# Second-half convolution and head gates of batches 1 to 3 as pairs of seven block products, and a larger planning margin for the heads of batch 0

**Trace summary.** The page is one execution under the profiler, slowest core; times in us unless marked ns, Lnnn a source line. Parts: engine busy times, 40 slices in busy tenths (PEclk is TensorE's granted clock), DMA queues, the critical chain, the costliest instruction groups (busy, mean ns, idle before and its releaser), DMA issues.

```text
span 2880.2 us, 55212 instructions; the slowest of 8 cores (2862.6 to 2880.2 us)
## 1 busy us (share of the span) xinstructions
PE 2780.3 (97%) x15546; PEld 1470.2 (51%) x15788; DVE 2000.3 (69%) x2999; ACT 1484.5 (52%) x2810; POOL 1031.0 (36%) x1394
## 2 busy tenths in 40 slices
PE   6998899999999999999999999999999999999998
PEld 4565544444466654444456664444446665444443
DVE  5897855675778954567579885456767887556665
ACT  6766544334577633433558753343465774243243
POOL 4667542231525520233244442123233553112212
PEclk9999999999999999999999999999999999999999
DMA  9999975775833332575573333358565334245444
GB/s 240 208 213 185 164 168 161 210 218 147 221 91 82 79 103 69 153 217 177 154 221 74 71 85 102 95 165 241 146 174 163 79 83 110 64 126 155 128 147 161
DMA packets 364264, 420.99 MB, mean 146 GB/s; under 512 B 212272, under 2 KB 244016, under 8 KB 363968
## 3 DMA queue, kind: packets, MB, share of 16 engines
q1 hardware_dynamic: 355040, 400.47, 50.6%
q0 software_dynamic: 8928, 16.98, 4.5%
HBM read 324.65 MB, written 65.60 MB: 135 GB/s over the span
## 4 chain that ended last, share of the span: by engine, by line
PE 71%; DMA 7%; DVE 7%; issue 6%; SPq 4%; POOL 3%; ACT 1%; DVEq 0%; POOLq 0%; ACTq 0%
PE ps L750 31%; PE ps L967 25%; PE ps L979 7%; PE ps L850 4%; SPq L1832 2%; DMA sb_onT<-sb_ON 1%; DMA wst<-sb_OS 1%; DVE sb_CS L1384 1%; DVE sb_ON L1384 1%; DMA sb_W<-wst 1%; POOL sb_stat L1607 1%; SPq L1822 1%; DMA sb_W<-w_all 1%; DMA sb_onT<-x 1%; DVE sb_GR L1108 1%
## 5 line engine op out<-in xcount | busy, mean ns | idle before, releaser
L750 PE MATMUL ps<-sb_uT,sb_W 128*128 128x512 bf16 (+2 forms) x6512 | 1368.2, 363 | 19.2 <-DMA sb_W<-wsc 4.3
L750 PEld LDWEIGHTS ps<-sb_uT,sb_W 128*128 128x128 bf16 x6656 | 642.4, 98 | 665.2 <-issue 27.5
L1677 POOL TENSOR_TENSOR sb_GR<-sb_CS 128x512 bf16<-128x512 f32 x128 | 163.5, 1280 | 648.9 <-DVE sb_CS L1384 648.9
L1668 POOL TENSOR_TENSOR sb_CS<-sb_CS 128x512 f32<-128x512 f32 x128 | 168.8, 1323 | 265.5 <-DVE sb_CS L1384 219.8
L967 PE MATMUL ps<-sb_GR,sb_W 128*128 128x512 bf16 x1056 | 262.0, 379 | 1.4 <-ACT sb_CS L1290 0.6
L1384 DVE SCALAR_TENSOR_TENSOR sb_CS<-sb_CS,sb_convw 128x512 f32<-128x512 bf16 x256 | 229.7, 909 | 33.4 <-ACT sb_CS L1276 22.9
L850 PE MATMUL ps<-sb_W,sb_uT 128*128 128x256 bf16 x2048 | 236.8, 273 | 1.0 <-ACT sb_AT L1202 0.9
L979 PE MATMUL ps<-sb_GR 128*128 128x512 bf16 x997 | 228.7, 381 | 4.3 <-POOL sb_GR L1677 2.4
L850 PEld LDWEIGHTS ps<-sb_W,sb_uT 128*128 128x128 bf16 x2048 | 197.3, 98 | 30.5 <-issue 5.2
L1607 POOL TENSOR_TENSOR sb_stat<-sb_stat,sb_cst 128x2 f32<-128x2 f32 (+2 forms) x257 | 197.7, 769 | 39.0 <-POOL sb_stat L1603 1.1
L1276 ACT ACTIVATE sb_CS<-sb_CS,sb_convw 128x512 f32<-128x512 bf16 x128 | 91.6, 720 | 220.7 <-DVE sb_ycT L1559 196.9
(11 more groups left out here) (191 smaller groups left out, 4363.1 us busy)
## 6 DMA issues: line engine op xcount, KB each, us to landing
sb_W<-wsc SPq DMA_DIRECT2D x272, 256.0 KB, 3.0
sb_W<-wst SPq DMA_DIRECT2D x128, 512.0 KB, 3.6
sb_W<-wst SPq DMA_DIRECT2D x128, 384.0 KB, 3.9
sb_onT<-x SPq DMA_DIRECT2D x50, 512.0 KB, 6.6
sb_GR<-x SPq DMA_DIRECT2D x40, 512.0 KB, 6.4
sb_OS<-w_pairs SPq DMA_DIRECT2D x32, 512.0 KB, 6.6
y<-sb_GR SPq DMA_DIRECT2D x32, 512.0 KB, 3.9
sb_ycT<-x SPq DMA_DIRECT2D x32, 512.0 KB, 7.0
```

What stands on the lines that cost most here:

```text
L750: last = e.matmul(out, lhsT=w_ap(key, k * 128, 128), rhs=uT(k, t, n), start=k == 0, stop=k == 7)
L1668: e.tensor_tensor(out=tcb(n), in0=tcb(n), in1=szb(n), op=ALU.mult).then_inc(*sig(*u))
L1677: e.tensor_tensor(out=mT(2 * p + i, s * 512, 512), in0=acc(0, i, s), in1=acc(2, i, s), op=ALU.add).then_inc(*sig(*u))
```

**Old kernel.**

- runs, us: 3167.72, 2883.58, 2895.64
- median, us: 2895.64
- profiled execution, time: 2881.7 us
- its slowest core, span: 2880.2 us (cores 2862.6 to 2880.2)
- TensorE matmul busy: 2780.3 us (97%), 15546 instructions
- VectorE busy: 2000.3 us (69%)
- ScalarE busy: 1484.5 us (52%)
- GpSimd busy: 1031.0 us (36%)
- mean granted TensorE clock, all cores: 0.995 to 0.997
- chain that ended last, by engine: PE 71%, DMA 7%, DVE 7%, issue 6%

**Computes.**

```python
def hybrid_layer(h, ...):
    u = rms_norm(h, g_pre)
    proj = jnp.einsum('bld,dn->bln', u, w_in)                # (B, L, N_IN)
    (c_b, c_c, c_x, c_z, q, k, v, r, lr_f, lr_b, m_a, m_b) = jnp.split(proj, split_idx, axis=-1)

    # mixer A: B * conv3(C * x), widened by SiLU gate
    y_conv = c_b * short_conv_centred(c_c * c_x, conv_w) * jax.nn.silu(c_z)
    p_conv = jnp.einsum('blc,cd->bld', y_conv, w_out_c)

    # mixer B: bidirectional gated linear attention over q, k, v; 4 heads, chunked
    o = o_f + o_b
    o = rms_norm(o, gla_g).reshape(bn, L, DV)
    y_gla = o * jax.nn.silu(r)
    p_gla = jnp.einsum('blc,cd->bld', y_gla, w_out_g)

    merged = jax.nn.sigmoid(m_a) * p_conv + jax.nn.sigmoid(m_b) * p_gla
    out = jnp.einsum('bld,de->ble', merged, w_out)
    return h + rms_norm(out, g_post)
```

**Change tried.** In batches 1 to 3 the second half's projections cb and z of j = 2 to 6, and the head gates r of the second half (quarters 2 and 3) of all eight j, are computed in nine pairs: two blocks of 128 output columns by two blocks of 512 tokens, each with two halves of the 1024 inputs, as seven block products of 4 matmuls each (units pg m1 to m7) where there were eight. The token sums of the second half (tu) serve these too, and are made earlier and in other buffers. For each pair GpSimd makes four weight sums (ws), ScalarE copies three partial results out of PSUM (gs), VectorE adds three (gf), and the gating of the convolution is done in two steps (zp, yp) in place of zm and cbm. The r units of quarters 2 and 3 thereby move from the heads stage and the first s6 into the second half's stage. In batch 0 the scheduler adds 1.6 us instead of 0.6 us to the estimated ends of operands that TensorE's units g, S, P, Pb and O take from other engines; this changes the order only. Some smaller moves: an activation that loads ScalarE's table first (mtab), another order of the first constants, and the squares of t7 written to the output's buffer.

```diff
...
+MARGIN_B0 = 1.6
...
+                margin = MARGIN_B0 if u[0] in ("g", "S", "P", "Pb", "O") and u[1] == 0 else MARGIN
                 if e == "pe" and any(self.engine[w] in ("act", "dve", "pool") for w in after[u]):
-                    t = max([t] + [end[w] + MARGIN for w in after[u] if self.engine[w] in ("act", "dve", "pool")])
+                    t = max([t] + [end[w] + margin for w in after[u] if self.engine[w] in ("act", "dve", "pool")])
...
-        if what == "u":
+        if what == "u" and not (b and hh):
             return at("GR", 32 * KB + "T1 T2 T3 T4".split().index(n) * 4096 + c * 1024, m)
-        region = "AT" if what == "y" else "OS" if b or hh else "GR"
-        return at(region, "T1 T2 T4".split().index(n) * 4096 + c * 1024, m)
+        if n == "T3":
+            return at("SB", (c - 2) * 1024, m) if c >= 2 else at("TB", c * 1024, m)
+        off = "T1 T2 T4".split().index(n) * 4096 + c * 1024
+        if what == "o":
+            return at("GR", off + (32 * KB if hh else 0), m) if b or not hh else at("OS", off, m)
+        return at("OS" if what == "u" else "AT", off, m)
...
+    PAIRS = [("z", 2), ("r", 0), ("z", 3), ("r", 1), ("z", 4), ("r", 2), ("z", 5), ("r", 3), ("z", 6)]
+
+    def paired(b, hh, j):
+        return b > 0 and hh == 1 and 2 <= j < 7
+
+    def conv_out(b, hh, j, n):
+        return "yp" if paired(b, hh, j) else "cbm", b, hh, j, n
+
+    def part_use(b, x, i, s):
+
+        what, j = PAIRS[x]
+        if what == "z":
+            return ("zs", b, 1, j, s) if i else ("zp", b, 1, j, s)
+        return "rsl", b, 2 * j + i, 2 + s
+
+    def part_buf(i, s):
+
+        return at("ON" if i else "KT" if s else "TF", 0, 512, F32)
+
+    def part_of(kind, j, n):
+
+        if kind == "r":
+            return PAIRS.index(("r", j // 2)), j % 2, n - 2
+        return PAIRS.index(("z", j)), int(kind == "z"), n
+
+    def pair_w(x, part):
+
+        return at("W2", x % 2 * 7168 + part * 1024, 512)
...
+            elif kind == "pg":
+                b, x, m = a
+                part, what = {"m1": (0, "B11"), "m2": (1, "B21"), "m5": (2, "T1"), "m6": (5, "T2"), "m7": (4, "T3"),
+                              "m4": (3, "T4"), "m3": (6, "B22")}[m]
+                q.wait_ge(*done(*w_load(("p", b, x))))
+                if m in ("m5", "m6", "m7", "m3"):
+                    q.wait_ge(*done("ws", b, x, ("m7", "m5", "m6", "m3").index(m)))
+                if m == "m6":
+                    q.wait_ge(*done("gs", b, x, 0, 0))
+                elif m == "m7":
+                    q.wait_ge(*done("gs", b, x, 0, 1))
+                elif m == "m4":
+                    q.wait_ge(*done("gs", b, x, 1, 1))
+                elif m == "m3":
+                    q.wait_ge(*done("gf", b, x, 1, 1))
+                if what[0] == "T":
+                    for c in (0, 1):
+                        q.wait_ge(*done("tu", b, 1, c, "T1 T3 T2 T4".split().index(what)))
+                else:
+                    tokens(b, 1024, 1024)
+                out = bank("pg", b, x, "m2" if m == "m2" else "m5" if m in ("m5", "m3") else "m1")
+                for c in range(4):
+                    if what[0] == "B":
+                        rhs = view(1, "u", 4 * (what[1] == "2") + c // 2 * 2, what[2] == "2")[:, c % 2, :]
+                    else:
+                        rhs = sum_buf(b, 1, "u", what, c)
+                    last = e.matmul(out, lhsT=pair_w(x, part)[:, c * 128:(c + 1) * 128], rhs=rhs,
                                     start=m in ("m1", "m2", "m5") and c == 0, stop=c == 3, skip_group_check=m not in ("m1", "m2", "m5"))
...
+        elif kind == "zp":
+            b, hh, j, n = a
+            x = part_of("cb", j, n)[0]
+            q.wait_ge(*done("gf", b, x, 0, n))
+            q.wait_ge(*done("t2", *a))
+            e.tensor_tensor(out=tcb(n), in0=tcb(n), in1=part_buf(0, n), op=ALU.mult).then_inc(*sig(*u))
+        elif kind == "yp":
+            b, hh, j, n = a
+            q.wait_ge(*done("zp", *a))
+            q.wait_ge(*done("zs", *a))
+            q.wait_ge(*done(*y_last(b, 0)))
+            e.tensor_tensor(out=yc(hh, j, n * 512, 512), in0=tcb(n), in1=szb(n), op=ALU.mult).then_inc(*sig(*u))
...
+            elif kind == "mtab":
+                q.wait_ge(*done("cst"))
+                e.activation(out=stat_of("m", 12)[:, 0:1], in_=cst[:, 0:1], func=AF.Square).then_inc(*sig(*u))
...
+            elif kind == "gs":
+                b, x, i, s = a
+                q.wait_ge(*done("pg", b, x, {(0, 0): "m1", (0, 1): "m6", (1, 1): "m7"}[(i, s)]))
+                if x:
+                    q.wait_ge(*done(*part_use(b, x - 1, i, s)))
+                elif i:
+                    for n in (6, 7):
+                        for z in range(2):
+                            q.wait_ge(*done("ox", b, 3, n, z))
+                elif s:
+                    q.wait_ge(*done("cx", b, 1, 2, 1))
+                else:
+                    q.wait_ge(*done(*fin(b, 0, 3, 3, 0, 0)))
+                e.activation(out=part_buf(i, s), in_=bank("pg", b, x, "m1"), func=AF.Copy).then_inc(*sig(*u))
...
-                e.activation(out=at("TB", 0, 1024), in_=pair("t7", *a)[:, :], func=AF.Square, scale=1.0 / 32.0,
+                yout_free(q, b, hh, il)
+                e.activation(out=yout(hh, il)[:, 0:512].bitcast(BF16), in_=pair("t7", *a)[:, :], func=AF.Square, scale=1.0 / 32.0,
...
+    def part_source(q, b, kind, j, n):
+
+        x, i, s = part_of(kind, j, n)
+        if (i, s) == (1, 0):
+            q.wait_ge(*done("pg", b, x, "m4"))
+            return bank("pg", b, x, "m1")
+        q.wait_ge(*done("gf", b, x, i, s))
+        return part_buf(i, s)
...
+            elif kind == "gf":
+                b, x, i, s = a
+                q.wait_ge(*done("pg", b, x, {(0, 0): "m2", (1, 1): "m5", (0, 1): "m3"}[(i, s)]))
+                q.wait_ge(*done("gs", *a))
+                src = bank("pg", b, x, "m2" if (i, s) == (0, 0) else "m5")
+                e.tensor_tensor(out=part_buf(i, s), in0=src, in1=part_buf(i, s), op=ALU.add).then_inc(*sig(*u))
...
+            elif kind == "ws":
+                b, x, n = a
+                q.wait_ge(*done(*w_load(("p", b, x))))
+                if n:
+                    q.wait_ge(*done("ws", b, x, n - 1))
+                out, in0, in1 = ((4, 0, 2), (2, 2, 3), (5, 2, 0), (6, 1, 5))[n]
+                e.tensor_tensor(out=pair_w(x, out), in0=pair_w(x, in0), in1=pair_w(x, in1),
+                                op=ALU.add if n == 1 else ALU.subtract).then_inc(*sig(*u))
...
+                elif what == "p":
+                    x = PAIRS.index(blk)
+                    for z in range(2):
+                        half = ("r", 2 * blk[1] + z) if blk[0] == "r" else (("cb", "z")[z], blk[1])
+                        q.wait_ge(*done("wb", *FIRST[half]))
+                        dst = at("W2", x % 2 * 7168 + z * 2048, 1024)
+                        e.dma_start(out=dst, in_=wsrc(wsc_d, half)).then_inc(*sig(*u))
...
+            rs = [("r", b, i - 4, x) for x in range(2 if b else 4)] if with_r and i > 3 else []
+            out += rs[:len(rs) // 2]
...
-                for x in range(2 if g == 1 else 0, 4):
+                for x in range(2 if g == 1 else 0, 2 if b else 4):
...
+    def add_pairs(b):
+
+        units = {"c": [(what, b, 1, j, n) for j in range(2, 8) for what in ("cc", "cx") for n in range(2)][2:],
+                 "t": [("t7", b, 0, il) for il in range(8)]}
+        between = [("cc", "cc"), ("cc", "c"), ("cc", "c")] + [("cc", "t")] * 5 + [("t", "t")]
+        for n in range(2):
+            add_dense(R_D2, units["c"].pop(0))
+        for x, (what, j) in enumerate(PAIRS):
+            for n in range(4):
+                add(POOL, R_CONV, "ws", b, x, n)
+            for m in ("m1", "m2", "m5", "m6", "m7", "m4", "m3"):
+                if m in ("m7", "m4"):
+                    for c in between[x][int(m == "m4")]:
+                        add_dense(R_D2, units[c].pop(0))
+                add_dense(R_D2, ("pg", b, x, m))
+                if m in ("m1", "m6", "m7"):
+                    add(ACT, R_EV, "gs", b, x, *{"m1": (0, 0), "m6": (0, 1), "m7": (1, 1)}[m])
+                if m in ("m2", "m7", "m3"):
+                    i, s = {"m2": (0, 0), "m7": (1, 1), "m3": (0, 1)}[m]
+                    add(DVE, R_EV, "gf", b, x, i, s)
+                    add_part(b, what, j, i, s)
+                if m == "m4":
+                    add_part(b, what, j, 1, 0)
+        for u in [("z", b, 1, 7, n) for n in range(2)] + units["t"] + [("cb", b, 1, 7, n) for n in range(2)]:
             add_dense(R_D2, u)
...
+    def add_part(b, what, j, i, s):
+
+        if what == "r":
+            add(ACT, R_EV, "rsl", b, 2 * j + i, 2 + s)
+            add(DVE, R_EV, "rm", b, 2 * j + i, 2 + s)
+        elif i:
+            add(ACT, R_EV, "zs", b, 1, j, s)
+        else:
+            add(VP, R_EV, "zp", b, 1, j, s)
+            add(VP, R_CONV, "yp", b, 1, j, s)
...
+        if b:
+            add_pairs(b)
```

(94 more changed lines are left out.)

137 lines of the change are left out of this document (63 added, 74 removed).

**Forecast.** TensorE was taken to bound the kernel where the change acts. Matmuls saved -24, pair waits +6, heads stage +6, batch 0 -6 gave -18 us from about 2889; predicted 2869 us, 80% range 2845 to 2897.

**Effect.** Run time stayed within half a per cent, up by 0.46%.

The changed kernel is slower. Its median is 2902.09 us (lowest 2892.38) against 2894.18 us (lowest 2880.86) of the kernel before, 20 runs each; the ratio is 1.0046, 95% interval 1.0033 to 1.0059, so about +13 us. The medians are of all 20 runs, while runs in which a die was held at a lower clock are left out of every ratio here.

A forecast was written before the change was run, and what follows sets the result against it.

The forecast's parts named there:

- The work saved: Batches 1 to 3, nine pairs each: 108 fewer matmuls at 0.218 to 0.227 us, so 23.5 to 24.5 us leave TensorE's path.
- The waits of the pairs: Pairs in batches 1 to 3: the added work costs TensorE only waits, 2 us a batch, 6 in all.
- The eviction work: Per pair, three ScalarE copies (0.594 us) and three VectorE additions from PSUM (0.69); each engine was said to have room.
- The heads stage without the head gates: Heads stage, batches 1 to 3: 27 us of independent matmuls a batch gone, costing 2 us a batch, 6 in all.
- Batch 0: Batch 0: ordering head units later may win some TensorE waits, and the activation table loads earlier; 6 us won, uncertain.

**Why the prediction was wrong.**

The prediction was 2869 us: 24 us of matmuls saved, 6 us given back by waits of the pairs, 6 by the heads stage, and 6 us won in batch 0, in all 18 us faster than about 2889 (which makes 2871; the forecast stands 2 us below its own sum). The chip showed the kernel 13 us slower (ratio 1.0046, 1.0033 to 1.0059). Two steps failed. The waits of the pairs were taken at 6 us: in the stage that holds the pairs they came to 14 us, of which 11 went away with weight sums cut to 16 columns, because GpSimd's full sums lengthen VectorE's operations and TensorE then waits; with waits elsewhere and a lower clock behind waits, the 23 us saved were lost again. With the larger margin taken out of the changed kernel the ratio was 1.0014 (0.9997 to 1.0030). And the larger planning margin in batch 0, credited with 6 us, costs 7 to 9 us: alone in the kernel before it gave 1.0024 (1.0007 to 1.0041). The two misses are of one size: in the profiles batches 1 to 3 came out 16.6 us above their part of the sum (-12 forecast, +4.6 measured), batch 0 16.2 us (-6 forecast, +10.2 measured; 13 to 15 by the ratios).

**The work saved: right.** The weight loads fell by 108. The first half's merge stage, from which 32 matmuls moved away, became 6.8 us shorter, 0.213 us each; 108 x 0.213 = 23 us left TensorE.

**The waits of the pairs: mis-sized, the first step that failed.** The prediction took 2 us a batch, since each engine has room by its busy share and four sums of 1.28 us fit into the 9.5 us that a pair and its neighbours hold TensorE (by the diff it is 52 to 60 matmuls, 11 to 13 us at the pace of this stage, so there was still more room). The room was there, but the engines do not work beside each other for free. TensorE's idle time in the second half's convolution stage (this and all that follows are means of the eight cores where no core is named) rose from 0.1 to 5.6, 5.5 and 3.2 us in batches 1 to 3. With the sums cut to 16 columns, everything else in order and place, the stage fell from 131.5, 130.4, 128.2 us to 127.0, 125.3, 123.8, 14.0 us in all. With each sum as four 16-column instructions, so that GpSimd was busy 75 of the former 86 us, it still fell to 126.4, 126.1, 124.0. With the full sums made but not waited for it did not fall (132.0, 132.3, 127.1). So neither TensorE's wait for the sums nor their place in GpSimd's queue explains the cost, but what they do to VectorE: its 128x512 multiply-add from SBUF took 1026 ns on average in batch 1's stage and 747 with the short sums, and VectorE was busy 101.2 us instead of 87.0 for the same work.

The kernel with the full sums made but not waited for shows the chain at one place (core 3; start, length): GpSimd's sums, then VectorE, ScalarE and TensorE.

```profile
1321.02 7.66 POOL L1843 TENSOR_TENSOR sb_W<-sb_W 128x512 bf16<-128x512 bf16 x5
```

```profile
1321.73 1.52 DVE L1229 TENSOR_TENSOR sb_GR<-sb_GR 128x1024 f32<-128x1024 f32 x1
1323.18 1.37 DVE L1674 TENSOR_TENSOR sb_onT<-sb_onT,sb_OX 128x512 bf16<-128x512 bf16 x1
1324.47 1.64 DVE L1539 SCALAR_TENSOR_TENSOR sb_CS<-sb_CS,sb_convw 128x512 f32<-128x512 bf16 x1
1326.03 0.68 DVE L1688 TENSOR_TENSOR sb_CS<-ps,sb_CS 128x512 bf16<-128x512 f32 x1
1326.63 1.04 DVE L1539 SCALAR_TENSOR_TENSOR sb_CS<-sb_CS,sb_convw 128x512 f32<-128x512 bf16 x1
1327.59 1.63 DVE L1224 TENSOR_TENSOR sb_ycT<-sb_CS 128x512 bf16<-128x512 f32 x1
```

```profile
1329.32 0.72 ACT L1411 ACTIVATE sb_CS<-sb_CS,sb_convw 128x512 f32<-128x512 bf16 x1 [6.30 <-DVE sb_ycT L1224]
1329.95 0.58 ACT L1389 ACTIVATE sb_ON<-ps 128x512 f32<-128x512 f32 x1
```

```profile
1330.67 1.46 PE L1066 MATMUL ps<-sb_OS,sb_W 128*128 128x512 bf16 x4 [3.03 <-ACT sb_ON L1389]
```

While GpSimd works on its sums, these six VectorE operations take 7.5 us from the first start to the last end. The same six in the kernel with four short sums took 4.1 us (1.21, 0.43, 0.74, 0.68, 0.73 and 0.70). ScalarE waits for the last of them ahead of its copy, and TensorE for the copy: a wait of 3.03 us, behind operations that took 3.4 us longer. So the wait table names ScalarE, and the time was lost on VectorE. In the changed kernel the same lateness shows as a wait for the last sum of a pair: of 5.3 us of waits in batch 1's stage 2.2 us are for such a sum, 1.9 us stand behind a load of the next batch's x (below), and the rest behind copies and additions.

The slowing itself is not new. In the kernel before, the multiply-add took 1041 ns on average over the same stage of batch 1: 749 where GpSimd was idle, but 1354 beside its 128x512 float32 products and 2084 beside its 128x1024 sums. On the slowest core its row was:

```profile
L1384 DVE SCALAR_TENSOR_TENSOR sb_CS<-sb_CS,sb_convw 128x512 f32<-128x512 bf16 x20 | 21.1, 1064 | 3.9 <-ACT sb_CS L1276 3.0
```

TensorE was idle 0.1 us there, and none of its products in that stage waited for copies or additions; the pairs' products do, as their waits in the diff show. So the change keeps VectorE slow with 36 more operations of GpSimd, and makes TensorE depend on it.

The Trainium skill, "GPSIMD Engine Reference", section Specifications, says that GpSimd shares its SBUF interfaces with VectorE and contends with VectorE instructions that have two SBUF inputs. This case agrees: the gating of two SBUF tensors took 652 ns against 419, the addition with one operand in PSUM 686 against 689.

**The eviction work: right to be small.** With the three copies and three additions of a pair also cut to 16 columns the stage was 126.2, 125.1 and 124.1 us, no better than with the short sums alone. Of the idle time that is left in batches 1 and 2 then, 1.3 to 1.8 us, the traces of all eight cores put 0.9 to 1.4 us down to one wait a batch: ScalarE's queue waits for the next batch's x, which lands 7 to 9 us after its issue, ahead of a copy that TensorE needs. The changed kernel has the same wait (1.9 us on average in batch 1). This was read, not tried: no run moved that load.

**The heads stage without the head gates: right.** Given 2 us a batch, it measured 1.3, 1.4 and 2.1 us more idle time, though the idle time that the estimate started from (9.4 us) was read from a stretch that also holds the end of batch 0. The stage became 18.5 us shorter for 96 matmuls less, which are 20.5 us; the other 32 that moved came from the first half's merge stage.

**The clock: left out.** The sum had no term for it. Means of the cores, the changed kernel lost 2.1, 1.5 and 3.0 us to a lower granted clock in batches 1 to 3, before 0.0, 0.2 and 0.9. Two stretches of the changed kernel right behind a wait of 1.90 us that ended at 1255.60 show it: 9 matmuls in 3.40 us at the level of 1.2 GHz (granted share 0.50), then 18 in 3.60 at 2.4 GHz (1.00).

```profile
1257.00:1260.40 3.40, 3.18 (x9) 1.20 (x9) 2.66 (x5) 0.93 (x3) 0.55 (x1) 0.50 0.52 162
1260.40:1264.00 3.60, 3.60 (x18) 1.64 (x17) 2.65 (x3) 1.58 (x3) 1.75 (x1) 1.00 1.02 281
```

The Trainium skill, "TensorE: Matmul & The Clock Gate", section on the HAM clock gate, says that TensorE's clock is gated by its recent activity and goes to half after idling. These rows agree in that the clock fell to half behind a wait. In batches 1 to 3 of the changed kernel the eight cores had 69 waits of 1.5 us or more; 31 were followed by a stretch at half clock, and no such stretch came without a wait of that length ahead of it.

Together, for batches 1 to 3: -23.1 us of matmuls, +20.4 of idle time (14.0 in the second half's stage, 4.8 in the heads stage, 1.6 elsewhere), +5.5 of clock, makes +2.8; measured were +4.6 us, and 1.8 us are not accounted for.

**Batch 0: the wrong sign, the second step that failed.** The prediction credited the new order with 6 us, because it saw 8.5 us of idle time in 288 to 360 us. That idle time alone did not say that later planning would fill it. In the changed kernel's profile batch 0 took 798.0 us instead of 787.8. Batch 0 varies from profile to profile: its stretch up to the first merge product took 418.6, 416.6 and 421.7 us in three profiles with the old margin and 424.2, 427.4, 421.6, 426.7, 417.2, 419.1 and 429.5 us in seven with the new one (of kernels whose batch 0 is the same but for the margin or smaller moves), means 419.0 and 423.7. The ratios carry the verdict: 1.0024 (1.0007 to 1.0041) for the margin alone, and 1.0046 against 1.0014 with it and without it in the changed kernel. In the same stretch TensorE's waits for the transposed keys (DMA sb_KT<-sb_GR) and for weights at first use (DMA sb_W<-w_all) came to 10.5, 11.9 and 11.8 us with the old margin, and to 12.4 to 18.2, 15.3 on average, with the new one. That is where the time shows; why the new order waits longer for these transfers was not tried, and stays open. A further 1 to 2 us come from elsewhere: the second half's convolution stage of batch 0 took 106.2 to 107.2 us in every kernel with the whole change, margin put back or not, and 105.0 to 105.1 without it; which of the smaller moves does that was not tried.

**What to carry to other kernels.**

Do not price extra work on GpSimd by its busy share alone: look which VectorE operations with two SBUF operands will run beside it, and take their slowed length (here 1026 instead of 747 ns on average) into the chain that TensorE waits for. The profile before showed it already, in the same operation's mean of 1064 ns on its slowest core. Where TensorE is 97% busy, a saving of 0.8% in matmuls is gone with a few waits of 2 us, each of which may cost clock as well. A wait table names the last releaser, not the cause: taking away the wait on GpSimd only moved the wait to ScalarE.

**What the runs showed of the hardware that was not expected.**

- GpSimd's sums of two bf16 tiles of 128x512 in SBUF (1.3 us each) lengthened VectorE's operations with two SBUF operands. In batch 1's stage of the changed kernel, on all eight cores, the multiply-add took 1266 ns on average where a sum ran beside it for 30% of its length or more, and 747 where GpSimd was idle; a bf16 gating of 128x512 took 1302 against 416.
- GpSimd's 16-column instructions did not do this, though four in place of one held it nearly as long (144 took 40.2 us, the 36 full ones 47.3): the multiply-add took 747 ns.
- Operations of VectorE with an operand in PSUM were not touched (686 and 689 ns).
